# A residual's squares summed by TensorE, ScalarE one round later, and an earlier store of the strict blocks

### Which function is being tuned?

```python
mix = heads @ w_out                              # output projection, 1024 x 1024
x = x + rms_norm(mix, g_mix_post)                # squares of mix, summed over 1024 features
hn = rms_norm(x, g_ffn_pre)                      # squares of x, summed over 1024 features
ff = (silu(hn @ w_gate) * (hn @ w_up)) @ w_down
x = x + rms_norm(ff, g_ffn_post)
```

```python
sa = einsum('bhvk,bhk->bhv', state, kk_t)
state = state * w_t[:, :, None, :] - sa[..., None] * (kk_t * a_t)[:, :, None, :] + v_t[..., None] * k_t[:, :, None, :]
y = einsum('bhvk,bhk->bhv', state, r_t)
```

### What does the change do?

Three things change. In the output projection ScalarE takes the residual's high part and square one round later (lag of ten units, not nine), VectorE does the residual's work ahead of the split of the weights, and the residual's squares are summed by eight float32 matmuls with ones per chunk and not by seven additions of GpSimd and one matmul. In the RWKV part the strict triangle of group 1 is stored and its blocks loaded before group 0's inverse goes out; `blocks` has two buffers for it; the first strict store stands near the head of the queue, and the transfers for head pair 1 stand behind the inverse of group 1. The level masks are made between groups 0 and 1, and the program's scratch space for dynamic DMA is 8192.

```diff
-            def add_x_square(e):                        # GpSimd, and its calls
-                ...
-                pool.tensor_tensor(at, at, mix[:, k, chunk(ch)], ALU.add).then_inc(x_sq_added, 1)
...
-                if n > KT:
-                    x_high_and_square(n - KT - 1)
+                if n >= KT + 2:
+                    x_high_and_square(n - KT - 2)
...
-            x_high_and_square(2 * KT - 1)
+            for e in (2 * KT - 2, 2 * KT - 1):
+                x_high_and_square(e)
...
-            def x_element(e):
-                k = e % KT
+            def x_element(e, since):
+                if e >= since + 3:
+                    x_low(e - 3)
+                if e >= since + 1:
+                    add_y(e - 1)
                 scale_y(e)
-                if k >= 1:
-                    add_y(e - 1)
-                if k >= 3:
-                    x_low(e - 3)
...
+                if n >= KT and n % KT:
+                    x_element(n - KT, 0)
                 if n + 2 < UNITS_OUT:
                     split_out(n + 2)
                 else:
                     split(0, n + 2 - UNITS_OUT)
-                if n == 2 * KT:
-                    x_tail(0)
-                if n >= KT:
-                    x_element(n - KT)
-            x_tail(1)
+                if n in (KT, 2 * KT):
+                    x_element(n - KT, 0)
+            x_tail(2 * KT - 1)
...
-                pe.wait_ge(x_sq_added, (KT - 1) * (ch + 1))
-                pe.matmul(sum_bank, c["ones"][:, :], mix[:, 0, chunk(ch)], start=True, stop=True).then_inc(x_summed, 1)
+                for k in range(KT):
+                    pe.wait_ge(x_squared, ch * KT + k + 1)
+                    mm = pe.matmul(sum_bank, c["ones"][:, :], mix[:, k, chunk(ch)], start=k == 0, stop=k == KT - 1)
+                mm.then_inc(x_summed, 1)
...
-    r_steps = [("strict", 0), ("gather", 0), ("tokens", 0)] + blocks_of[0] + [("strict", 1)]
+    r_steps = [("strict", 0), ("gather", 0), ("tokens", 0), ("strict", 1)] + blocks_of[0]
...
-        blocks, turned = s.sb("blocks", [BLOCKS, BLOCK * BLOCK]), s.sb("turned", [BLOCKS, BLOCK * BLOCK])
+        blocks, turned = s.sb("blocks", [BLOCKS, 2, BLOCK * BLOCK]), s.sb("turned", [BLOCKS, BLOCK * BLOCK])
...
-            def strict_blocks(g):
+            def strict_saved(g):
                 if g:
                     sp.wait_ge(blocks_in, 16 * g)
                 sp.wait_ge(dve_done, strict_done(g))
                 part_waits(sp, parted)
                 sp.dma_start(dense(strict_d), nn[:, g % 2, :, :]).then_inc(strict_out, 16)
-                if g:
-                    sp.wait_ge(blocks_out, 32 * g)
+
+            def blocks_loaded(g):
+                if g >= 2:
+                    sp.wait_ge(blocks_out, 32 * (g - 1))
...
-            load_v(0, 0)
+            strict_saved(0)
             sp.wait_ge(keys_zero, 1)
             load_k(0, 0)
             load_k(0, 1)
+            blocks_loaded(0)
+            load_v(0, 0)
             sp.wait_ge(state_zero, 1)
             load_states(0)
             load_v(0, 1)
-            early.load(sp, 1)
-            load_q(1)
-            load_gate(0)
...
                     elif kind == "block" and item[2] == last_part:
                         inverse_blocks(item[1])
+                        if item[1] == 1:
+                            early.load(sp, 1)
+                            load_q(1)
+                            load_gate(0)
...
-            level_masks(pool, levels, levels_made)
...
+                    if item == ("block", 1, 0):
+                        level_masks(pool, levels, levels_made)
...
-    nc = bacc.Bacc("TRN2", target_bir_lowering=False, num_devices=1)
+    nc = bacc.Bacc("TRN2", target_bir_lowering=False, num_devices=1, dynamic_dma_scratch_size=8192)
```

More of the change, by code:

```diff
@@ L687, in heads_and_ffn @@
         y_scaled, x_added, x_hi, x_lo = s.sem("y_scaled"), s.sem("x_added"), s.sem("x_hi"), s.sem("x_lo")
-        x_squared, x_sq_added = s.sem("x_squared"), s.sem("x_sq_added")
+        x_squared = s.sem("x_squared")
         x_summed, x_log, x_rstd = s.sem("x_summed"), s.sem("x_log"), s.sem("x_rstd")
@@ L744, in add_y_square @@
                 pool.tensor_tensor(at, at, sq[:, n % 2, :], ALU.add).then_inc(y_added, 1)
-            def add_x_square(e):
[L747 to L751, removed]
-                pool.tensor_tensor(at, at, mix[:, k, chunk(ch)], ALU.add).then_inc(x_sq_added, 1)
             sums.on_pool(pool)
@@ L757, in _ @@
                     add_y_square(n)
[L758 to L762, removed]
         @block.scalar
@@ L932, in x_low, with x_tail @@
                                          ).then_inc(x_lo, 1)
-            def x_element(e):
-                k = e % KT
-                scale_y(e)
-                if k >= 1:
-                    add_y(e - 1)
-                if k >= 3:
-                    x_low(e - 3)
-            def x_tail(ch):
-                last = ch * KT + KT - 1
+            def x_element(e, since):
[3 more added lines that the diff above has]
+                    add_y(e - 1)
+                scale_y(e)
+            def x_tail(last):
                 add_y(last)
@@ L1037, in _ @@
                     split(0, n + 2 - UNITS_OUT)
-                if n == 2 * KT:
-                    x_tail(0)
-                if n >= KT:
-                    x_element(n - KT)
-            x_tail(1)
+                if n in (KT, 2 * KT):
+                    x_element(n - KT, 0)
+            x_tail(2 * KT - 1)
             for k in range(KT):
-                x_element(2 * KT + k)
+                x_element(2 * KT + k, 2 * KT)
                 if k == 5:
                     split(0, 2)
-            x_tail(2)
+            x_tail(3 * KT - 1)
             one(0, True, False)
@@ L2342, in strict_blocks @@
                 sp.dma_start(dense(strict_d), nn[:, g % 2, :, :]).then_inc(strict_out, 16)
-                if g:
-                    sp.wait_ge(blocks_out, 32 * g)
+            def blocks_loaded(g):
+                if g >= 2:
+                    sp.wait_ge(blocks_out, 32 * (g - 1))
                 sp.wait_ge(strict_out, 16 * (g + 1))
                 part_waits(sp, parted)
-                sp.dma_start(blocks.rearrange("z (i j) -> z i j", j=BLOCK), diagonal(strict_d)).then_inc(blocks_in, 16)
+                sp.dma_start(blocks[:, g % 2, :].rearrange("z (i j) -> z i j", j=BLOCK), diagonal(strict_d)
+                             ).then_inc(blocks_in, 16)
             def inverse_blocks(g):
@@ L2353, in inverse_blocks @@
                 part_waits(sp, parted)
-                for dram, of in ((t_d, blocks), (u_d, turned)):
+                for dram, of in ((t_d, blocks[:, g % 2, :]), (u_d, turned)):
                     sp.dma_start(diagonal(dram), of.rearrange("z (i j) -> z i j", j=BLOCK)).then_inc(blocks_out, 16)
@@ L2381, in rwkv_steps @@
                     if kind == "strict":
-                        strict_blocks(item[1])
+                        if item[1]:
+                            strict_saved(item[1])
+                            blocks_loaded(item[1])
                     elif kind == "block" and item[2] == last_part:
                         inverse_blocks(item[1])
+                        if item[1] == 1:
+                            early.load(sp, 1)
+                            load_q(1)
+                            load_gate(0)
                     elif kind == "st_in" and item[2] == 1 and item[1] + 1 < NPAIR:
@@ L2438, in rwkv_steps @@
                             part_waits(pool, parted)
-                        invert_blocks(pool, blocks, turned, share, blocks_done, item[1], item[2])
+                        if item[1] and item[2] == last_part:
+                            pool.wait_ge(blocks_out, 32 * item[1])
+                        invert_blocks(pool, blocks[:, item[1] % 2, :], turned, share, blocks_done, item[1], item[2])
                     elif item[0] == "state_out":
```

### What does the profiler show before the change?

One profiled execution on the slowest core, in us unless ns is written; L12 is line 12 of the kernel. 1 busy time (PEld: TensorE's weight loads), 2 busy tenths in 40 slices (PEclk: granted clock), 3 DMA queues, 4 the chain that ended last, 5 costly groups with the idle time before them and its releaser, 6 DMA issues. The chain is left out here.

```text
span 3739.6 us, 53150 instructions
## 1 busy us (share of the span) xinstructions
PE 3448.5 (92%) x19948; PEld 3112.4 (83%) x19948; DVE 1811.5 (48%) x3368; ACT 1217.0 (33%) x2254; POOL 406.0 (11%) x876
## 2 busy tenths in 40 slices
PE   7999787999999889999999989988877999999997
PEld 7999674656565588999999988987667999999997
DVE  6444324566666555334433456324665534433436
ACT  5433232545454553111111134112455311111113
POOL 0000113222233032000000000000203100000000
PEclk8999887989999899999999999998989999999998
DMA  4323551122111141111111111223533111111111
GB/s 139 102 96 112 162 178 40 42 67 74 38 41 29 53 144 46 51 45 39 45 45 39 39 35 59 88 72 132 171 95 99 46 40 45 45 44 40 39 51 48
DMA packets 346747, 263.17 MB, mean 70 GB/s; under 512 B 79046, under 2 KB 309770, under 8 KB 346597
## 3 DMA queue, kind: packets, MB, share of 16 engines
q1 hardware_dynamic: 334776, 218.34, 20.0%
q0 software_dynamic: 11824, 42.93, 3.2%
HBM read 202.60 MB, written 58.62 MB: 70 GB/s over the span
## 5 line engine op out<-in xcount | busy, mean ns | idle before, releaser
L449 PE MATMUL ffn_ps<-heads_hi,ffn_w_hi 128*128 128x368 f32 x2496 | 832.6, 334 | 26.3 <-DVE ffn_w_lo L907 24.2
L450 PE MATMUL ffn_ps<-heads_lo,ffn_w_hi 128*128 128x368 f32 x2496 | 829.0, 332 | 0.0
L451 PE MATMUL ffn_ps<-heads_hi,ffn_w_lo 128*128 128x368 f32 x2496 | 826.7, 331 | 0.0
L449 PEld LDWEIGHTS ffn_ps<-heads_hi,ffn_w_hi 128*128 128x128 f32 x2496 | 473.2, 190 | 30.4 <-DVE ffn_w_lo L907 25.7
L450 PEld LDWEIGHTS ffn_ps<-heads_lo,ffn_w_hi 128*128 128x128 f32 x2496 | 472.3, 189 | 2.1 <-issue 1.1
L451 PEld LDWEIGHTS ffn_ps<-heads_hi,ffn_w_lo 128*128 128x128 f32 x2496 | 472.5, 189 | 0.0
L449 PE MATMUL ffn_ps<-ffn_h_hi,ffn_w_hi 128*128 128x368 f32 x1056 | 349.8, 331 | 0.0
L451 PE MATMUL ffn_ps<-ffn_h_hi,ffn_w_lo 128*128 128x368 f32 x1056 | 349.0, 330 | 0.0
L450 PE MATMUL ffn_ps<-ffn_h_lo,ffn_w_hi 128*128 128x368 f32 x1056 | 348.1, 330 | 0.0
L1016 DVE TENSOR_TENSOR mix<-ffn_ps,mix 128x368 f32<-128x368 f32 x480 | 255.2, 541 | 170.8 <-PE ffn_ps L451 170.1
L817 ACT ACTIVATE ffn_w_hi<-ffn_w_raw 128x1024 fp32r<-128x1024 f32 x132 | 136.3, 1047 | 442.3 <-PE ffn_ps L451 442.3
(11 more groups left out here) (494 smaller groups left out, 6162.3 us busy)
## 6 DMA issues: line engine op xcount, KB each, us to landing
ffn_w_raw<-in_w_ffn_gate_dram SPq DMA_DIRECT2D x44, 512.0 KB, 3.8
ffn_w_raw<-in_w_ffn_up_dram SPq DMA_DIRECT2D x44, 512.0 KB, 3.9
ffn_w_raw<-in_w_ffn_down_dram SPq DMA_DIRECT2D x44, 512.0 KB, 3.7
first_w_raw<-in_w_in_ab_dram SPq DMA_DIRECT2D x27, 512.0 KB, 4.0
ffn_w_raw<-in_w_out_ab_dram SPq DMA_DIRECT2D x24, 512.0 KB, 4.1
ffn_w_raw<-in_w_out_c_dram SPq DMA_DIRECT2D x24, 512.0 KB, 4.2
rwkv_prep<-xT POOLq DMA_DIRECT2D x4, 2208.0 KB, 7.4
qkv_proj<-qk_out_sb POOLq DMA_DIRECT2D x16, 552.0 KB, 3.0
```

The source lines that it names most:

```text
L449: pe.matmul(out, w_hi, x_hi, start=first, stop=False)
L450: pe.matmul(out, w_hi, x_lo, start=False, stop=False)
L451: return pe.matmul(out, w_lo, x_hi, start=False, stop=last)
```

### What were the times without the change?

| what | value |
|---|---|
| time, median of three runs | 3739.07 us (3738.1 to 3750.17) |
| profiled execution, its own time | 3741.6 us |
| its span | 3739.6 us |
| TensorE busy | 3448.5 us, 92% |
| VectorE, ScalarE, GpSimd busy | 1811.5, 1217.0, 406.0 us |
| mean granted TensorE clock | 0.953 |
| TensorE's wait for GpSimd's sums of squares of `mix`, output projection of layer 0 (1290 to 1425 us) | 15.9 us in 2 waits |
| the same in layer 1 (2805 to 2945 us) | 15.9 us in 2 waits |
| TensorE's longest wait in the attention and RWKV stage, at L2540 | 23.8 us, ends at 594 us |

### What happened to the run time?

Run time went down by 1.3%.

The changed kernel took 3693.69 us (median of 4 runs, 3688.38 to 3694.33) against 3738.59 us before (median of 4): ratio 0.9871, 95% interval 0.9848 to 0.9893, 44.9 us less.

What follows compares the result with a forecast made beforehand. TensorE was taken to set the pace, at 92% of the span. The terms -16 - 36 + 26 gave about -27 us with small extras, so 3712 us, between 3694 and 3729 us.

Steps and rivals of the forecast that it cites:

- -16 us in the RWKV part: RWKV part: group 0 starts some 17 us earlier, group 1 follows directly, shortening TensorE's 23.8 us wait; -16 us.
- -36 us in two output projections: Output projections: with the ScalarE-VectorE loop open, rounds take TensorE's own time; about 18 us back per layer, 36 for two.
- +26 us for the new sums on TensorE: Output projections: eight sums for one in three chunks of two layers, 42 more at about 0.63 us, 26 us on TensorE.
- 18 us, less a few for the transfers now standing ahead of group 2: RWKV part: `tu` loaded at about 572, not 590.6; 18 us gained, a few deducted for transfers ahead of group 2.
- about 9 us in 1360 to 1380 and 9 us in 1400 to 1420: Each output projection: TensorE's loss in two stretches, about 9 us each, at clocks of 0.74 and 0.87.
- clock included: Output projections: the about 18 us expected back per layer already counts the clock's effect.
- GpSimd's additions were barely waited for: Output projections: waits for GpSimd's additions were only 0.9 us a layer.
- The strongest way to the other side: Rounds stay slow (weights landing late), 26 us come on top, RWKV gain moves to group 2: about 3757 us; slower 0.07.

### Why was the prediction right in direction and wrong in size?

The forecast was 3712 us, 27 us less, as -16 us in the RWKV part, -36 us in two output projections, and +26 us for the new sums on TensorE. The kernel took 3693.69 us, 45 us less and 0.3 us below the forecast's range (3694 to 3729 us). The main cause is the one that was named: ScalarE's and VectorE's rounds waited for each other, 5.64 us a round where TensorE needs 4.0, and with the loop open each output projection gets 20 us shorter. That was measured with the changed order and the squares of the residual still added by GpSimd: 20.9 and 19.6 us, 3673.3 us in all. The loop was opened by two edits together, ScalarE a round later and VectorE's residual ahead of its split of the weights; which of them is needed stays open. All three terms were mis-sized, and all three to the same side.

*The RWKV part: -16 us forecast, 23.5 to 25 measured.* The mechanism held. TensorE stood idle for 23.8 us for the inverse of group 1, whose chain began late because the first strict store stood in SyncE's queue behind 3.8 MB for pair 1, so that its blocks were loaded 10.4 us after it was issued and not 2.5 us as in the changed kernel; GpSimd began group 0 at 555.4 us before and at 536.9 us after, and the wait fell to 3.7 us. With the output projections changed and the RWKV part left as before, the kernel took 3718.78 us, so this part is worth 25.1 us by the runs; by the traces it is 23.5 us up to the output projection. What failed is the term "18 us, less a few for the transfers now standing ahead of group 2". `tu`, the inverse that TensorE waits for, was loaded 21.2 us earlier, not 18; 1 to 2 us of that come from a shorter wait at 417 us (7.8 us, not 9.9), which the forecast did not have. And the deduction had no ground: those transfers do make group 2's blocks wait 12.7 us between store and load, but with them put back to the front, where group 2's blocks come 12 us earlier, the kernel took 3694.86 us, the same within the intervals. A delay that TensorE's other work covers should not have been priced.

*The output projections: -36 us forecast, -40.5 measured.* The step that failed is "about 9 us in 1360 to 1380 and 9 us in 1400 to 1420", "clock included". It read the loss of two stretches of 20 us from the busy share, 11.0 us of TensorE in each. But the same two stretches hold 50 and 61 TensorE records where a full 20 us hold 118, and at 0.167 us a product that is 11.4 + 9.5 = 20.9 us. The difference is half clock: a TensorE at 1.2 GHz is busy and slow. The kernel before shows it at the first of the two waits (TensorE in order of time):

```profile
1364.52 0.33 PE L451 MATMUL ffn_ps<-heads_hi,ffn_w_lo 128*128 128x368 f32 x1
1372.78 1.56 PE L1080 MATMUL ffn_ps<-ffn_gate,ones 128*128 128x368 f32 x2 [7.94 <-POOL ffn_gate L744]
...
1374.76 0.51 PE L451 MATMUL ffn_ps<-heads_hi,ffn_w_lo 128*128 128x368 f32 x1
1375.06 0.51 PE L449 MATMUL ffn_ps<-heads_hi,ffn_w_hi 128*128 128x368 f32 x1
...
1377.40 0.33 PE L451 MATMUL ffn_ps<-heads_hi,ffn_w_lo 128*128 128x368 f32 x1
1377.57 0.33 PE L449 MATMUL ffn_ps<-heads_hi,ffn_w_hi 128*128 128x368 f32 x1
```

After 7.94 us of standing still the products start 0.30 to 0.31 us apart until 1377.2 us, with a granted clock of 0.50, and 0.17 us apart from then on, with one of 0.99. The Trainium skill, page "TensorE: Matmul & The Clock Gate", section "What's actually happening", names two levels of this clock, 1.2 and 2.4 GHz, the lower one after idleness; the trace agrees, with these 0.31 and 0.17 us.

*The new sums: +26 us forecast, +20 measured.* A sum is 0.62 us (11 records in 3.56 us give 0.65, and a part of that is the tail of the last one; the forecast took 0.63), and 42 more of them are 26 us of TensorE's time. With the squares added by GpSimd again, and all else as changed, the kernel took 3673.3 us, 20.4 us less than the changed one. The step that failed is that "GpSimd's additions were barely waited for". It rests on TensorE's wait for them in layer 0 before:

```profile
PE ffn_ps L1088 <- POOL mix L752: 0.9, 1, 0.9
```

Priced by this wait, the additions cost nearly nothing. But with the loop open and the additions on GpSimd, TensorE's one remaining wait for sums is 2.55 us and not 1.82, and the clock falls to half behind it. So taking the additions off GpSimd gives back about 3 us of the 13 in each layer.

*The strongest way to the other side*, rounds that stay slow for another reason, did not come: a round fell from 5.64 to 4.03 us. (Its 3757 us are 8 us short of what it says: 26 us on top of 3739 are 3765 us.) Rounds stay slow where only the sums move to TensorE and ScalarE and VectorE keep their old order: TensorE's waits for the sums of squares of `mix` in layer 0 stay at 12.7 of 15.9 us, and the kernel took 3746.93 us, slower than before. So the sums on TensorE are not the source of the gain; they cost 20 us of it.

A small part of the 45 us looks like luck: in the profiled executions 3.6 us lie between the first down projection and the second output projection, which the change doesn't touch, and that stretch varies by 5 us among kernels that are alike in it.

### What carries over to other kernels?

Read a stretch of TensorE by the number of its records and not by its busy share alone, since after a wait the engine can be busy at half speed: here 11.0 us of busy time in 20 us held 50 records of 118. Where two engines wait for each other once in each round, look for an order in which one of them uses what the other made a round ago: here it took away the wait of 2.97 us in each round, and moving work off a third engine did not. In a queue that issues in order, look for the short transfer that a chain of engines hangs on, and put it ahead of the large ones that nobody needs yet.

### What did the runs show of the hardware?

GpSimd's and VectorE's operations made each other slower. In the rounds before, GpSimd's addition of the residual's squares took 2.0 us where its addition of the squares of `mix`, of the same size, took 1.0 us, and VectorE's scaling beside it took 1.31 us; with these additions taken off GpSimd and nothing else changed the scaling took 0.60 us. With the residual's additions on GpSimd and ScalarE a round behind, VectorE's low part took 1.035 us in the mean of 18 in layer 0's output projection, and with them on TensorE 0.594 us in the mean of 17. The Trainium skill, page "SBUF — State Buffer", section "Who interferes with whom", says that a VectorE instruction with two SBUF inputs contends with a GpSimd instruction that reads SBUF; the traces agree with these numbers. It lengthened the rounds only where VectorE stood in the loop (5.64 us against 4.94 us a round); with the loop open the rounds took 4.03 us with and without it.

In layer 0 a wait of 1.82 us before a sum left the clock at its full level (the sum took 0.86 us), and waits of 2.55 and 7.94 us did not (1.56 us). The length of the wait alone does not decide it: in the kernel before the granted clock was 1.00 after a wait of 2.64 us (447 to 448 us) and 0.50 after one of 1.93 us (985 to 986 us).
